# Banded attention: mask addition and maximum with the sink in one VectorE instruction per head

### What is the reference?

```python
def sink_softmax(logits, sink):
    m = jnp.maximum(jnp.max(logits, -1, keepdims=True), sink)
    e = jnp.exp(logits - m)
    return e / (jnp.sum(e, -1, keepdims=True) + jnp.exp(sink - m))

def swa_mixer(h, wq, wk, wv, q_norm_w, k_norm_w, sinks, wo):
    ...
    s_meta = jnp.einsum('bnikgd,bjkd->bnkgij', qb, km).astype(jnp.float32)
    s_band = jnp.einsum('bnikgd,bnjkd->bnkgij', qb, kband).astype(jnp.float32)
    ...
    s_band = jnp.where(valid[None, :, None, None], s_band, -jnp.inf)
    p = sink_softmax(jnp.concatenate([s_meta, s_band], -1), sink[None, None, :, :, None, None])
    ...
```

### Which lines change?

The mask addition of each head becomes a `tensor_tensor_reduce`: it adds the mask, writes the masked scores, and leaves in `q[1]` the maximum of these scores and the head's sink, from which its reduction starts. The reduction over both heads (step 2) and the maximum with the sink go. In `SWA_ORDER` the entries `att.1.2` to `att.16.2` are taken out and the other entries keep their order; items m0 and m1 are as before.

```diff
@@ -2807,15 +2806,10 @@
                 V.wait_ge(*T.at("aS", k))
                 if p > 4:
                     V.wait_ge(*T.at("aT", k - 5))
-                V.e.tensor_tensor(b[:, 0, 0:nk], B[2][:, 0:nk], C(mask), ALU.add).then_inc(*V.up("mask0", k))
-                V.e.tensor_tensor(b[:, 1, 0:nk], B[3][:, 0:nk], C(mask), ALU.add).then_inc(*V.up("mask", k))
-            elif s == 2:
+                V.e.tensor_tensor_reduce(b[:, 0, 0:nk], B[2][:, 0:nk], C(mask), 1.0, snk[:, 0:1], ALU.add, ALU.max, q[1][:, 0:1]).then_inc(*V.up("mask0", k))
+                V.e.tensor_tensor_reduce(b[:, 1, 0:nk], B[3][:, 0:nk], C(mask), 1.0, snk[:, 1:2], ALU.add, ALU.max, q[1][:, 1:2]).then_inc(*V.up("mask", k))
+            elif s == 3:
                 V.wait_ge(*V.at("mask", k))
-                V.e.reduce_max(q[0], b[:, :, 0:nk], AX.X).then_inc(*V.up("amax", k))
-            elif s == 3:
-                V.wait_ge(*V.at("amax", k))
-                V.e.tensor_tensor(q[1], q[0], snk, ALU.max).then_inc(*V.up("smax", k))
-                V.wait_ge(*V.now())
                 V.e.tensor_tensor(q[2], snk, q[1], ALU.subtract).then_inc(*V.up("sgap", k))
                 ts(q[1], q[1], -1.0, ALU.mult).then_inc(*V.up("sneg", k))
             elif s == 5:
```

More of the change, by code:

```diff
@@ L193 @@
 pj.sv.1.1 pj.sv.1.2 sq.0.0 sq.0.3 sq.0.1 sq.0.2 kn.scl.0 sq.0.4 kn.scl.1 sq.0.5 kn.scl.2 kn.scl.3 sq.1.0 qn.0.0 qn.0.1
[L194 to L212, removed]
+sq.1.1 qn.0.2 sq.1.3 sq.1.2 qn.0.3 sq.1.4 att.1.0 att.1.1 qn.0.4 sq.1.5 att.2.0 sq.2.3 att.1.3 att.2.1 sq.2.0 qn.1.0
@@ new lines @@
+att.3.0 att.3.1 att.1.4 qn.1.1 att.2.3 att.4.0 qn.1.2 att.1.5 att.2.4 att.2.5 att.1.6 att.4.1 sq.2.4 sq.2.1 att.3.3
+qn.1.3 att.3.4 att.2.6 sq.2.2 att.1.7 att.1.8 sq.2.5 att.5.0 att.5.1 att.2.7 qn.1.4 att.6.0 qn.2.0 att.2.8 att.5.3
+att.6.1 att.3.5 att.1.9 att.4.3 att.2.9 att.7.0 att.1.10 att.7.1 att.3.6 qn.2.1 sq.3.0 att.8.0 att.3.7 qn.2.2 sq.3.1
+sq.3.3 sq.3.4 att.5.4 att.3.8 att.7.3 att.8.1 att.4.4 att.4.5 att.2.10 att.6.3 att.3.9 att.4.6 att.5.5 att.5.6 qn.2.3
+att.7.4 att.8.3 att.6.4 att.7.5 att.4.7 att.4.8 att.8.4 att.7.6 att.3.10 sq.3.2 att.m0.0 sq.3.5 qn.2.4 att.m0.1 qn.3.0
@@ new lines @@
+att.8.5 att.4.9 att.5.7 att.6.5 att.6.6 att.4.10 att.m0.2 att.9.0 att.5.8 qn.3.1 att.m0.3 att.6.7 att.9.1 qn.3.2
+att.6.8 att.m0.4 att.9.3 att.10.0 att.10.1 att.5.9 att.9.4 att.5.10 qn.3.3 att.6.9 att.8.6 qn.3.4 att.6.10 att.7.7
+att.m1.0 att.m0.5 att.7.8 att.m1.1 att.8.7 att.m0.6 att.8.8 att.11.0 att.m0.7 att.11.1 att.7.9 att.m1.2 att.11.3
+att.m0.8 att.10.3 att.12.0 att.11.4 att.m1.3 att.8.9 att.9.5 att.9.6 att.12.1 att.7.10 att.m1.4 att.13.0 att.m0.9
+att.10.4 att.m1.5 att.10.5 att.m0.10 att.m1.6 att.13.1 att.8.10 att.10.6 att.m0.11 att.9.7 att.14.0 att.m1.7 oh.0.0
@@ new lines @@
+att.9.8 att.10.7 att.9.9 att.14.1 att.13.3 att.15.0 oh.3.0 att.10.8 att.12.3 oh.2.0 att.m1.8 att.15.1 att.10.9
+att.12.4 att.11.5 att.9.10 att.16.0 att.m1.9 att.11.6 att.10.10 att.12.5 oh.1.0 att.12.6 att.11.7 att.11.8 att.m1.10
+att.14.3 pj.so.0.0 att.14.4 att.m1.11 att.15.3 att.16.1 att.11.9 att.13.4 pj.so.0.1 att.12.7 att.12.8 pj.so.0.2
+att.15.4 att.13.5 att.11.10 att.13.6 pj.so.0.3 pj.so.1.0 att.14.5 att.13.7 att.13.8 att.12.9 att.14.6 pj.so.1.2
+att.12.10 att.14.7 att.15.5 att.16.3 att.13.9 att.14.8 att.16.4 att.13.10 att.15.6 att.16.5 att.16.6 att.14.9 att.15.7
@@ L213 @@
+att.15.8 att.14.10 oh.4.0 oh.6.0 oh.5.0 pj.so.1.1 att.16.7 att.16.8 att.15.9 att.16.9 att.15.10 att.16.10 pj.so.1.3
+oh.7.0
 """
```

### What does the profiler show before the change?

The page is one execution under the profiler, slowest core; times in us unless marked ns, Lnnn a source line. Parts: engine busy times, 40 slices in busy tenths (PEclk is TensorE's granted clock), DMA queues, the critical chain, the costliest instruction groups (busy, mean ns, idle before and its releaser), DMA issues.

```text
span 1722.2 us, 23937 instructions
## 1 busy us (share of the span) xinstructions
PE 1574.0 (91%) x9264; PEld 1202.8 (70%) x9264; DVE 1211.2 (70%) x2395; ACT 867.9 (50%) x1701; POOL 354.6 (21%) x319
## 2 busy tenths in 40 slices
PE   7999998879798797888878999999999999999999
PEld 6899997434344343343224788989999976789999
DVE  6697666686877777778547689577775548777764
ACT  5657742454544545445335663245554436465542
POOL 2010001345443444445433004100000100010000
PEclk9999999899999999999999999999999999799999
DMA  7333453999999999999999322123444522035444
GB/s 272 124 121 123 154 202 143 391 423 426 427 424 418 427 415 427 427 411 427 426 428 400 140 106 99 42 106 148 172 167 165 187 111 82 25 124 195 175 169 146
DMA packets 64632, 421.66 MB, mean 245 GB/s; under 512 B 8196, under 2 KB 12552, under 8 KB 16648
## 3 DMA queue, kind: packets, MB, share of 16 engines
q0 software_dynamic: 36864, 268.45, 37.2%
q1 hardware_dynamic: 27360, 150.63, 24.2%
q10 hardware_dynamic: 296, 1.06, 0.2%
HBM read 419.07 MB, written 1.05 MB: 244 GB/s over the span
## 4 chain that ended last, share of the span: by engine, by line
PE 65%; DMA 16%; DVE 12%; ACT 4%; issue 1%; POOL 1%; DVEq 0%; POOLq 0%
PE bank L430 64%; DMA uv<-in_uv,idx 16%; DVE lows L501 3%; DVE uv L1581 2%; PE bank L435 1%; ACT dg L442 1%; ACT acts L442 1%; ACT wp L438 1%; POOL sqT L637 0%; ACT L442 0%; DVE cacc L446 0%; DVE t L808 0%; DMA slabs<-in_w_in 0%; DVE cva L446 0%; ACT sc L442 0%
## 5 line engine op out<-in xcount | busy, mean ns | idle before, releaser
L430 PE MATMUL bank<-uv,dg 128*128 128x512 f32 x1024 | 497.2, 626 | 87.8 <-ACT dg L442 87.8
L430 PEld LDWEIGHTS bank<-uv,dg 128*128 128x128 f32 x1024 | 189.6, 197 | 364.8 <-ACT dg L442 189.5
L1581 DVE CUSTOM_DVE_ANT_0 uv<-uv,htok 128x1024 f32<-128x1024 f32 x256 | 313.0, 1223 | 158.1 <-DMA uv<-in_uv,idx 155.6
L1730 POOL DMA_INDIRECT uv<-in_uv,idx x256 | 287.8, 1124 | 430.6 <-PE bank L430 332.3
L430 PE MATMUL bank<-hn,lows 128*128 128x272 f32 (+2 forms) x704 | 200.9, 285 | 0.0
L501 DVE TENSOR_TENSOR lows<-slabs,wp 128x2048 fp32r<-128x2048 f32 (+1 forms) x77 | 167.0, 2168 | 42.2 <-ACT wp L438 41.8
L442 ACT ACTIVATE acts<-acts,rcol 128x1 f32<-128x1 f32 x256 | 74.2, 290 | 202.0 <-DVE acts L1581 201.7
L438 ACT ACTIVATE wp<-slabs 128x2048 fp32r<-128x2048 f32 (+1 forms) x77 | 138.7, 1801 | 68.0 <-DMA slabs<-in_dn 33.8
L637 POOL TENSOR_TENSOR sqT<-sqT 128x272 f32<-128x272 f32 (+1 forms) x35 | 37.9, 1083 | 512.8 <-ACT sqT L442 511.1
L430 PE MATMUL bank<-hh,lows 128*128 128x272 f32 x448 | 133.2, 297 | 0.0
L430 PEld LDWEIGHTS bank<-hn,lows 128*128 128x128 f32 x704 | 132.6, 188 | 0.0
(11 more groups left out here) (412 smaller groups left out, 3015.4 us busy)
## 6 DMA issues: line engine op xcount, KB each, us to landing
slabs<-in_up SPq DMA_DIRECT2D x44, 1024.0 KB, 4.8
slabs<-in_w_in SPq DMA_DIRECT2D x28, 1024.0 KB, 4.9
slabs<-in_dn SPq DMA_DIRECT2D x32, 704.0 KB, 4.0
slabs<-in_wkv SPq DMA_DIRECT2D x8, 1024.0 KB, 4.7
slabs<-in_w_out SPq DMA_DIRECT2D x8, 1024.0 KB, 4.7
slabs<-in_pq SPq DMA_DIRECT2D x7, 1024.0 KB, 9.3
slabs<-in_wq SPq DMA_DIRECT2D x4, 1024.0 KB, 4.8
slabs<-in_wo SPq DMA_DIRECT2D x4, 1024.0 KB, 4.8
```

The source lines that it names most:

```text
L430: ins = T.e.matmul(pr[2] if len(pr) > 2 else out, pr[0], pr[1], start=(start and k == 0), stop=(stop and k == len(pairs) - 1), skip_group_ ...
L1581: V.e.tensor_tensor_reduce(u_, u_, htok[:, n, :], 1.0, 0.0, ALU.mult, ALU.add, acts[:, n, e_:e_ + 1]).then_inc(*V.up("dot", q))
L1730: G.e.indirect_dma_start(uv[q % NU][:, :], None, d["uv"][:, :], bass.IndirectOffsetOnAxis(ap=idx[:, n, e_:e_ + 1], axis=0)).then_inc(s_uv[ ...
```

### What were the times without the change?

| | |
|---|---|
| time, median of 3 runs | 1724.29 us (1720.07 to 1726.1) |
| profiled execution: time, span | 1724.03 us, 1722.2 us |
| granted TensorE clock, mean of the span | 0.968 |
| busy share of the span | TensorE 91%, VectorE 70%, ScalarE 50%, GpSimd 21% |
| chain that ended last, by engine | TensorE 65%, DMA 16%, VectorE 12%, ScalarE 4% |

### Did it help?

Run time stayed within half a per cent, down by 0.25%.

The changed kernel takes 1717.49 us (median of 20 runs, 1713.08 to 1730.88) against 1721.87 us before (median of 20, 1719.5 to 1726.26). The ratio is 0.9975, with a 95% interval from 0.9963 to 0.9986: faster by 4.4 us, a quarter of a per cent. The profiled execution took 1713.82 us, its span is 1712.0 us and its mean granted clock 0.975 (before: 0.968).

A forecast was written before the change was run, and what follows sets the result against it. VectorE and TensorE were taken as both nearly full in the banded layer, TensorE alone in its half-clock stretch. A net chain gain of 2 to 3 us plus 1 us for the clock gave 1720.5 us, range 1709 to 1729.

The forecast's parts named there:

- what VectorE sheds: Banded layer: sixteen reductions and maxima, 9.1 plus 2.4 us of busy time, go; VectorE's net relief is 6 to 9 us.
- the fused instruction: Each of 32 mask additions in the banded layer costs an estimated 80 to 160 ns more, 2.6 to 5.2 us.
- the gain on the chain: Chain of waits: reductions 3.5 us and maxima 1 us leave, additions grow about 2 us; net gain 2 to 3 us.
- the clock: Full clock through the 0.59 stretch, 1473 to 1498 us, returns up to 10 us; one chance in three, 1 us counted.
- The other side: Later score-bank release makes TensorE wait, bringing a second half-clock stretch: about 1731 us; slower by over 0.3% given 0.16.

### Why was the prediction right, and which of its terms were not?

**The cause.** The forecast was 1720.5 us, 3.8 us less than the 1724.29 us then known; measured were 1717.49 against 1721.87 us, 4.4 us less. The main cause, in the traces, is TensorE's clock. In two traces of the kernel before, the banded layer (first mask step to eighth output addition) takes 90.74 and 90.80 us, with about 20 us at half clock; in three of the changed one 83.88 to 83.91 us with about 7 us. That is 6.9 us of layer time, of which 1.1 us come before the clock falls and the rest between the thirteenth and the sixteenth item's mask step, where one stretch of 20 us at half clock became two of about 3. That the median run's 4.4 us have the same cause is argued from these traces and not shown run by run.

**Over all runs.** The granted clock averages 0.9697 in 40 runs of the kernel before, taken beside the experiments, and 0.9715 in 20 of the changed one. Time x (1 - clock) averages 52.2 and 49.0 us, time x clock 1670.3 and 1669.2 us; the first is the time lost to the lower clock if TensorE set the pace throughout. Counted so, of a mean gain of 4.3 us, 3.3 (standard error 1.3) are clock and 1.1 (0.6) work. This counts the clock of the whole span, most of which lies ahead of the layer. Between the first traces of the two kernels it differs by 12 us, of which 6.6 lie in the layer, so it cannot put the 3.3 us down to the layer. The changed kernel's runs spread from 1713 to 1731 us, and the longer ones have the lower clock (correlation -0.89). The eleven traces of these two kernels and their variants take 1422.3 to 1428.4 us ahead of the layer and 205.2 to 205.3 behind it; with a layer of 83.9 us that makes spans of 1711 to 1718 us. The spans of 15 of the 20 runs lie there, and those of five at 1719 to 1729 us. In these five the layer was longer than in the changed kernel's traces, or what runs ahead of it longer than in any trace. By this estimate such long runs are part of why the traced layer gains 6.9 us and the median run 4.4; no trace of a long run shows which part it was.

**Right: what VectorE sheds.** A net relief of 6 to 9 us was forecast; in the layer VectorE's busy time fell from 72.20 to 64.65 us, by 7.6 us.

**A little too dear: the fused instruction.** It was put at 80 to 160 ns more than a plain addition, for an accumulator read and lost overlap. From start to start the median is 0.42 us against 0.35 us at 272 elements and 0.29 against 0.22 us at 144, so about 70 ns; the read of 78 ns is recorded as starting together with the next instruction. A pair of additions grew by 0.14 us where 0.2 to 0.3 us were put down.

**Too large: the gain on the chain.** A net 2 to 3 us was expected from taking reductions and maxima off the chain of waits. At full clock the ninth mask step comes 32.95 us after the first where it came 33.88 us, the thirteenth 46.52 where it came 47.62: 1.1 us. The rest stopped at TensorE, which is busy 46.41 of those 46.52 us; the chain now runs through it without a break for the mask step. The forecast had warned that TensorE's queue is close behind, but took nothing off the sum for it. Taking away 2.3 us more of VectorE's work (no maximum at all) gave 1718.32 us and a layer of 83.74 us, nothing more.

**Too small: the clock.** The return of the clock was given one chance in three and 10 us at most, but only 1 us of the sum, where a third of 10 us would have been 3.4. In the traced layer, two thirds of the half-clock time is gone in all three executions, and behind its thirteenth mask step the layer is 5.8 us shorter; over all runs the count of the whole span gives about 3.3 us. The two errors have opposite signs and cancel; that the total came out closer than its parts is luck.

**What ties the two together.** The scores of the next item wait for VectorE's mask step, so VectorE's time bears on how closely TensorE's work is packed: up to the thirteenth mask step TensorE idled 0.74 us before the change and 0.11 us after it. With the removed reductions put back as idle work beside the fused instructions, the layer had about 35 us at half clock and took 97.23 us in its trace, and the kernel's median was 1725.78 us (one of its twelve runs took 1710.08 us at a mean clock of 0.977, so the loss does not come each time). The half clock of the kernel before also hangs on the 16-column matmuls of the meta tokens' items: with these cut to one head in eight (one pair in four for the scores), the kernel without the change went to 1714.23 us and its layer to 7 us of half clock, with all of VectorE's work in place. With the same cut the changed kernel took 1715.96 us, so there the change is worth nothing that these runs can tell; its trace has 13 us of half clock, with TensorE packed more closely (0.45 us idle in the layer against 2.3 us). So closer packing is not by itself what shortens the half clock. What decides just when the clock falls and returns stays open. It falls about 48 us after the first mask step in all five traces of the two kernels; the change alters when it comes back. And 72 extra full-width matmuls put there to hold it up made the half clock longer: the kernels took 1746.26 us without the change and 1740.38 us with it, and one trace of each has about 50 us (in the slowest of six runs, 1754.17 us) and 26 us at half clock.

**The other side.** The strongest case against the forecast was a second half-clock stretch from later bank release, at about 1731 us. A second stretch did come: all three traces of the changed kernel have two, each of about 3 us. But the first is so much shorter that together they are 7 us where there were 20, and in these traces TensorE waits less and not more. One of the 20 runs, at 1730.88 us and a clock of 0.964, is of the size that was feared; it has no trace.

The Trainium skill, page "TensorE: Matmul & The Clock Gate", part 1, says that the gate sets the clock by how busy the engine has lately been, that it has two levels, and that the slow matmuls' count varies from run to run of the same kernel. On the two levels these runs agree: slices of the stretch stand at 0.50 and 1.00. On the spread they agree too: 20 runs of one kernel have mean clocks from 0.964 to 0.975. On the first point they add that TensorE was recorded busy for 21.04 of 21.04 us at a mean clock of 0.52, so busy as a profile records it did not bring the full clock back here.

### What carries over to other kernels?

When an engine off the bottleneck is made faster, read two terms: what it takes from the chain before the bottleneck engine is full again (here 1.1 of 7.6 us), and what the moved work does to TensorE's clock (here 5.8 us in the traced layer). Look for stretches at half clock in the trace of before, and at what TensorE does just ahead of them: narrow matmuls there can cost more than their own time (here 7.8 us came back in the kernel before, for matmuls estimated at 4.6 us). Compare the granted clock of many runs before a few microseconds are put down to instructions, and ask whether the traced executions are typical of them.

### What did the runs show of the hardware that was not expected?

- The half-clock stretches repeat closely in traced executions of one kernel (layers of 90.74 and 90.80 us; 83.88, 83.91 and 83.88 us), though the layer's start varies by 5 us, and they begin about 48 us after the first mask step in all five.
- TensorE can be busy without a gap and stay at half clock: from the thirteenth to the sixteenth mask step of the kernel before it is busy 21.04 of 21.04 us at a mean clock of 0.52.
- 72 extra 128x128 matmuls of 240 columns among the narrow ones made that worse: in the same part of the layer the clock was 0.50 for 42.06 us, in a trace of a run of 1754.17 us, the slowest of six.
- The accumulator read behind a fused add-and-maximum (78 ns) is recorded as running beside the next VectorE instruction. The fused instructions still stand about 70 ns further apart than plain additions.
